# Late weight units of a hybrid transformer layer loaded by four 32-partition transfers each

**Profile.** How to read it: one execution, slowest core, us unless ns; L and a number is a source line. 1 busy time by engine, 2 the same in 40 slices (tenths; PEclk the granted TensorE clock), 3 DMA queues, 4 the chain that set the end, 5 groups by cost and what they waited for, 6 DMA issues and landing times.

```text
span 303.4 us, 8011 instructions; the slowest of 8 cores (297.9 to 303.4 us)
## 1 busy us (share of the span) xinstructions
PE 269.9 (89%) x3492; PEld 194.0 (64%) x3492; DVE 138.8 (46%) x370; ACT 102.4 (34%) x230; POOL 61.7 (20%) x126
## 2 busy tenths in 40 slices
PE   7699889899999999999999998975866979699992
PEld 3244434368778865698887466675753758678960
DVE  1988376945037667415465565301052132324250
ACT  2521657334640000333378834301321020113141
POOL 9420089981130200026531100000000000000000
PEclk9799999959999999999999999997997988778886
DMA  6999625160000015429069996899999999980001
GB/s 209 260 322 322 245 49 229 26 254 6 11 2 9 11 25 144 145 70 238 14 186 330 311 320 244 235 333 321 284 352 343 334 348 333 306 324 8 4 0 35
DMA packets 12210, 57.19 MB, mean 188 GB/s; under 512 B 6544, under 2 KB 6800, under 8 KB 8720
## 3 DMA queue, kind: packets, MB, share of 16 engines
q1 hardware_dynamic: 12176, 56.69, 59.0%
HBM read 56.16 MB, written 0.52 MB: 187 GB/s over the span
## 4 chain that ended last, share of the span: by engine, by line
PE 76%; DVE 8%; ACT 6%; issue 6%; DMA 2%; SPq 0%; DVEq 0%; ACTq 0%
PE ps L640 73%; PE ps L748 2%; DMA hT<-frame 2%; ACT L1048 1%; DVE hT L1360 1%; ACT arena L1080 1%; DVE gkv L1322 1%; DVE rows L1450 1%; PE ps L711 1%; DVE gq L1322 1%; DVE utok L1455 0%; ACT L1133 0%; ACT L1083 0%; ACT gkv L1098 0%; DVE mov L1448 0%
## 5 line engine op out<-in xcount | busy, mean ns | idle before, releaser
L640 PE MATMUL ps<-hT,ring 128*64 128x66 f32 (+2 forms) x432 | 69.3, 337 | 4.7 <-DVE hT L1360 2.6
L640 PEld LDWEIGHTS ps<-hT,ring 128*64 128x64 f32 (+1 forms) x432 | 34.0, 154 | 35.1 <-issue 29.2
L640 PE MATMUL ps<-mok,arena 128*64 128x66 f32 x768 | 26.9, 236 | 5.7 <-issue 5.7
L640 PE MATMUL ps<-ring,hT 128*128 128x256 f32 x128 | 31.0, 398 | 0.3 <-ACT arena L1114 0.3
L640 PEld LDWEIGHTS ps<-mok,arena 128*64 128x64 f32 x768 | 26.6, 151 | 7.0 <-issue 7.0
L640 PEld LDWEIGHTS ps<-ring,hT 128*128 128x128 f32 x128 | 25.0, 200 | 6.0 <-issue 2.5
L1292 ACT ACTIVATE magz<-const,vec 128x64 f32<-128x64 f32 x44 | 11.7, 336 | 45.8 <-DVE const L1644 45.8
L1644 DVE TENSOR_TENSOR const<-ps,gate 128x264 f32<-128x264 f32 x11 | 4.8, 434 | 48.5 <-PE ps L640 37.1
L640 PEld LDWEIGHTS ps<-arena 128*64 128x64 f32 (+1 forms) x444 | 21.1, 146 | 6.0 <-issue 4.9
L640 PE MATMUL ps<-arena 128*64 128x64 f32 (+1 forms) x444 | 24.0, 234 | 0.9 <-issue 0.5
L1650 DVE SCALAR_TENSOR_TENSOR magz<-const,vec,magz 128x64 f32<-128x64 f32 x88 | 18.2, 278 | 13.3 <-ACT magz L1292 13.3
(11 more groups left out here) (302 smaller groups left out, 427.4 us busy)
## 6 DMA issues: line engine op xcount, KB each, us to landing
ring<-weights SPq DMA_DIRECT2D x11, 2048.0 KB, 15.0
arena<-weights SPq DMA_DIRECT2D x8, 2048.0 KB, 16.9
hT<-weights SPq DMA_DIRECT2D x2, 2048.0 KB, 18.2
hT<-frame SPq DMA_DIRECT2D x8, 256.0 KB, 7.2
ring<-weights SPq DMA_DIRECT2D x4, 512.0 KB, 11.3
rot<-weights SPq DMA_DIRECT2D x2, 1024.0 KB, 11.5
s5w<-weights SPq DMA_DIRECT2D x2, 1024.0 KB, 14.9
const<-constants SPq DMA_DIRECT2D x1, 1482.0 KB, 16.1
```

Of the source, the lines that this page charges most:

```text
L640: return pe.matmul(out, lhsT, rhs, start=start, stop=stop)
```

**Starting point.**

- time, median of 3: 303.28 us (303.24 to 305.04)
- the profiled execution: 305.19 us; span of its slowest core (core 0) 303.4 us
- spans of the 8 cores: 297.9 to 303.4 us
- TensorE busy: 269.9 us, 89% of the span
- mean granted clock, core 0: 0.926 of full speed
- DMA: 57.19 MB, mean 188 GB/s over the span
- unit into the ring, issue to landing: 15.0 us (median of 11)
- unit into arena, issue to landing: 16.9 us (median of 8)

**Reference program.**

```python
h = rmsnorm(x, norm1_g);  proj = h @ w_in                      # 1024 -> 2408 columns
o_a = gated_deltanet(...); o_b = moba_attention(...)
o_c = mla_attention(..., w_uq, w_ukv, ...); o_d = s5_ssm(..., glu_w, ...)
x = x + jnp.concatenate([o_a, o_b, o_c, o_d], axis=-1) @ w_out  # 1024 x 1024
h = rmsnorm(x, norm2_g)
gate, val = jnp.split(causal_dwconv(h @ ffn_w_up, ffn_conv_w), 2, axis=-1)   # 1024 x 5632
x = x + (jax.nn.silu(gate) * val) @ ffn_w_down                               # 2816 x 1024
return rmsnorm(x, final_norm_g)
```

**Modification.** Units from `U_LATE` = 5 on (the late input unit, `w_out`, up and down) are loaded by four transfers, of partitions 0 to 31, 32 to 63, 64 to 95 and 96 to 127. A row is whole as before: 16 KB, or in the slot of two pieces, 8 KB for each piece, so that slot takes eight transfers in place of two. Units 0 to 4 stay as they are. The count that TensorE waits for grows with the number of transfers; it still waits for the whole unit.

```diff
+PARTS_OF_UNIT = 4
...
+        def parts(u):
+
+            n, rows = UNIT // len(slots[slot_of[u]]), P if u < U_LATE else P // PARTS_OF_UNIT
+            out = []
+            for r in range(0, P, rows):
+                for i, piece in enumerate(slots[slot_of[u]]):
+                    m = n if u < UNITS - 1 else min(n, D * (JF - DPU * (UNITS - 1 - U_DOWN0)) - n * i)
+                    if m > 0:
+                        out.append((piece[r:r + rows, 0:m], a["weights"][u][r:r + rows, n * i:n * i + m]))
+            return out
+
         def loaded(u):
 
-            return slot_loaded[slot_of[u]], 16 * len(slots[slot_of[u]]) * turn[u]
+            mine = [v for v in STREAM[:STREAM.index(u) + 1] if slot_of[v] == slot_of[u]]
+            return slot_loaded[slot_of[u]], 16 * sum(len(parts(v)) for v in mine)
...
-                pieces = slots[slot_of[u]]
-                n = UNIT // len(pieces)
-                for i, piece in enumerate(pieces):
-
-                    m = n if u < UNITS - 1 else min(n, D * (JF - DPU * (UNITS - 1 - U_DOWN0)) - n * i)
-                    if m > 0:
-                        sp.dma_start(piece[:, 0:m], a["weights"][u][:, n * i:n * i + m]).then_inc(loaded(u)[0], 16)
+                for place, weights in parts(u):
+                    sp.dma_start(place, weights).then_inc(loaded(u)[0], 16)
```

**Estimate beforehand.** The prediction took the rate of 32-partition transfers to decide: from 152.5 us, 17.5 units plus about 8 us behind the last landing end at 313 us (8.7 us a unit) to 327 us (9.5 us); forecast 317 us, range 301 to 333.

**Outcome.** New time over old: 1.143, so slower.

The changed kernel takes 347.1 us (median of 4 runs, 346.77 to 347.37) beside 304.2 us of the kernel before on the same chip: the ratio is 1.143, with a 95% interval of 1.138 to 1.148. It is 43 us slower. In some executions the cores of one die show a lower clock and run some per cent longer; all ratios leave these out, and so do the times that are called means. Its profiled execution has a span of 345.2 us on core 5, the slowest.

What follows compares the result with a forecast made beforehand.

Steps and rivals of the forecast that it cites:

- a last unit that lands after TensorE wants it: End of the late weight stream: above about 7.8 us a unit, the last lands after 295.18 us, when its matmuls started before.
- TensorE does not wait for weight units: Late weight stream before the change: it runs over 20 us ahead; TensorE's gaps fall inside one unit's matmuls, put to issue.
- The extra issues cost nothing: Load queue on SyncE: three more issues per whole unit, 0.33 us each, on a queue with time to spare.
- The rate of the transfers: Late units by 32-partition transfers: between 8.7 us a unit (midway) and 9.5 us (two thirds of the rate), from 6.3 us.
- the prediction's own sum: Late stream: issue near 152.5 us, plus 17.5 units' time, plus 2.4 us of matmuls and 5.8 us behind them.
- The end is the last landing plus 8 us: Kernel's end: after the last unit lands, only its 2.4 us of matmuls and the 5.8 us behind them follow.
- The slack of over 20 us in the last unit: Last unit before the change: load traffic nearly stopped by 280 us, matmuls start at 295.18 us; stream put over 20 us ahead.

**Why the prediction was wrong.**

The measured 347.1 us lies far above the 317 us that were predicted and outside the range of 301 to 333 us, though the direction was right. The direction came out right by another path than the forecast one, a last unit that lands after TensorE wants it: no unit was late. The main cause of the slowdown is this: transfers into 32 neighbouring partitions move 217 GB/s where those of 128 moved 331, so the DMA engines stay full until about 329 us in place of 272, and through all that time TensorE gets its next 256 instructions, which come by the same DMA engines, only every 9.6 us in place of 7.7. Its gaps behind 195 us grow from 15.2 to 44.4 us.

- **TensorE does not wait for weight units: right for the kernel before, and still so where the prediction expected the contrary.** It let the last unit hold up the end as soon as a unit takes longer than 7.8 us. At 9.7 us the unit lands at 329 us and is used at 337.5 us. With TensorE's waits for all but the first feed-forward unit taken out of the changed kernel, and that one unit used throughout, it still took 347.0 us with 47.8 us of such gaps.
- **The extra issues cost nothing: right.** They take about 0.42 us each on SyncE, which still waits most of the time. With four transfers of every fourth partition, as many issues as in the changed kernel, the kernel took 301.6 us beside 302.8.
- **The rate of the transfers: mis-sized.** The prediction took two thirds of the old rate, 9.5 us a unit, as its bound and expected a time between that and 8.7 us. Measured are 217 GB/s, 2.10 MB / 217 = 9.7 us a unit, held without a break for 120 us. With it the prediction's own sum, an issue at 152.5 us, 17.5 units to come and 8.2 us behind the landing, gives 152.5 + 170 + 8.2 = 330 us, inside the range. It has the last landing at 322 us, where 329 was measured: it left no pause in the stream behind 152.5 us, but from 150 to 160 us the DMA engines were busy for 0.44 of the time after the change (0.60 before), and the first `w_out` unit was issued 2 us later. The Trainium skill, "SBUF — State Buffer", section on the DMA port swizzle, gives 218 GB/s for partitions 0 to 31; the trace agrees with 217.
- **The end is the last landing plus 8 us: wrong, and the step that failed.** The prediction saw gaps inside units that were put to issue, noted that they weren't waits for weights, and then carried them over unchanged, as if they had nothing to do with the stream. They have: each ends 1.2 to 1.6 us after a packet of 16 KB of instructions has arrived, and that packet goes through the same full DMA engines. From the last landing to the end of the span it was 16 us, not 8. With four useless units of 128 partitions added behind the stream of the kernel before, two gaps (2.1 and 2.8 us) appeared where there had been none, and the time rose from 302.8 to 307.0 us. With three useless units by transfers into 32 neighbouring partitions they were 5.5 and 5.0 us, and the time rose from 302.2 to 313.0 us.

Where the time went, on the chains of the two slowest cores: the feed-forward matmuls start at 206.4 us before and 220.4 us after, and the last ends at 297.6 and 339.4 us. That part grew from 91.2 to 119.0 us, by 27.8. Its gaps put to issue sum to 13.9 us before (1.64 + 1.28 + 2.91 + 3.02 + 0.47 + 2.20 + 2.40) and 37.4 us after (1.11 + 4.28 + 2.48 + 4.17 + 1.49 + 5.51 + 0.29 + 5.79 + 5.62 + 0.63 + 6.07): 23.5 us. Of the other 4.3 us, 3.9 are TensorE's own busy time, 77.30 us before and 81.23 after at the same mean granted clock of 0.83 (what made it longer is not shown), and 0.3 a wait for VectorE before the last matmuls:

```profile
206.36:297.58 91.22, 77.30 (x1528) 63.18 (x1528) 26.20 (x110) 18.25 (x59) 0.00 (x0) 0.83 0.72 240
```

```profile
220.43:339.43 119.00, 81.23 (x1528) 66.18 (x1528) 26.19 (x110) 18.25 (x59) 0.00 (x0) 0.83 0.92 198
```

Ahead of the feed-forward part 14 us were lost, of which about 8 are gaps of the same kind (10.0 us after from 130 us on, beside 1.8 before; the longest is 6.23 us and ends at 212.5 us) and 2 were there before the change acts (this execution issues the first `w_out` unit at 136.4 us in place of 134.4). The other 4 weren't taken apart; the granted clock was 0.66 from 190 to 200 us, where it was 1.00 before.

What makes the slow stream slow was told apart by two runs. With both sides of each transfer at every fourth partition the rate was 332 GB/s and the time 301.6 us. With only the memory side at every fourth row and 32 neighbours written, it was 217 GB/s and 345.8 us. So the writing side sets it, not the number of transfers nor the reading. What stays open is why an instruction packet needs 9.6 us in one stream and 7.7 us in the other. The length of the rows ahead of it alone doesn't set it: with four transfers of 4 KB rows over all 128 partitions the packets came 7.4 us apart, the gaps behind 240 us were 2.8 to 4.6 us, and the kernel took 308.1 us beside 302.8.

**What to carry to other kernels.**

If a load must be cut into parts, let each part span all partitions evenly; taking every fourth partition kept the full rate here, 32 neighbours lost a third of it. Before you call a DMA stream "ahead of need" and so free, look at TensorE's gaps put to issue: if they come every 256 instructions and only while the DMA engines are full, the stream is likely to cost time through instruction packets. Then a longer stream costs more, even one of bytes that nothing reads: 4 us for four useless units at the full rate here, 11 us for three at the slow one.

**What was not expected.**

- The pace of TensorE in the full stream is nearly independent of its work: blocks of 256 narrow instructions run in 4.0 us and then stand for 5 to 6 us, and blocks with wide down matmuls in them take 9 us and stand for under 1.7 us. In the changed kernel behind 241 us either kind lets the next begin 9.3 to 10.0 us after it began itself.
- The slack of over 20 us in the last unit looked like safety and was none: with only the first feed-forward unit waited for, the changed kernel was as slow, 347.0 us.
- Cutting a unit by columns into four transfers of 4 KB rows lowered the rate only from 331 to 306 GB/s from 200 to 270 us, but cost 1.9%.
